# Moving the early dense weight loads of a hybrid encoder step from the recurrent stage into the input stage

**Profile.** The page is one execution under the profiler, slowest core; times in us unless marked ns, Lnnn a source line. Parts: engine busy times, 40 slices in busy tenths (PEclk is TensorE's granted clock), DMA queues, the critical chain, the costliest instruction groups (busy, mean ns, idle before and its releaser), DMA issues.

```text
span 605.8 us, 20192 instructions; the slowest of 8 cores (593.4 to 605.8 us)
## 1 busy us (share of the span) xinstructions
PE 549.7 (91%) x9212; PEld 496.9 (82%) x9212; DVE 263.3 (43%) x812; ACT 163.5 (27%) x411; POOL 1.6 (0%) x6
## 2 busy tenths in 40 slices
PE   4999887998997989989999999999999889778898
PEld 3788775775876777777879999999999779778898
DVE  2666999976665566675432211100003741111000
ACT  4500213116473464645413111100001323111000
POOL 0000000000000000000000000000000000000000
PEclk9899989999998899989999999999999978887888
DMA  8995411011118000002058999997886839998800
GB/s 200 338 320 165 81 25 26 6 41 40 33 17 286 36 6 4 3 5 73 7 151 304 311 344 346 347 336 265 271 273 237 277 122 315 334 328 295 278 11 10
DMA packets 35252, 104.02 MB, mean 172 GB/s; under 512 B 18144, under 2 KB 21568, under 8 KB 24032
## 3 DMA queue, kind: packets, MB, share of 16 engines
q1 hardware_dynamic: 25952, 98.07, 49.3%
q10 hardware_dynamic: 9152, 4.64, 3.1%
q0 software_dynamic: 64, 0.03, 0.0%
HBM read 100.16 MB, written 2.80 MB: 170 GB/s over the span
## 4 chain that ended last, share of the span: by engine, by line
PE 72%; DVE 13%; issue 5%; SPq 4%; DMA 3%; ACT 3%; ACTq 0%; DVEq 0%
PE PS L1089 23%; PE PS L1091 17%; PE PS L518 11%; SPq L426 3%; PE PS L811 2%; DMA XF<-in_xT 2%; PE PS L1024 2%; PE PS L830 1%; PE PS L735 1%; PE PS L709 1%; DMA XR<-in_xT 1%; PE PS L832 1%; PE PS L495 1%; PE PS L1103 1%; PE PS L849 1%
## 5 line engine op out<-in xcount | busy, mean ns | idle before, releaser
L2269 DVE TENSOR_TENSOR XR<-PS,XR 128x144 f32<-128x144 f32 (+1 forms) x32 | 8.6, 275 | 119.1 <-PE PS L1089 66.9
L2278 DVE SCALAR_TENSOR_TENSOR H<-PS,RSTD 128x144 f32<-128x144 f32 (+1 forms) x64 | 17.6, 275 | 92.8 <-PE PS L1089 49.7
L518 PE MATMUL PS<-XNB,WB 128*128 128x264 f32 (+1 forms) x192 | 43.5, 376 | 3.8 <-DVE Z L1667 3.8
L1574 ACT ACTIVATE H<-H 128x144 f32<-128x144 f32 (+1 forms) x64 | 18.9, 296 | 93.8 <-DVE H L2278 93.7
L518 PEld LDWEIGHTS PS<-XNB,WB 128*128 128x128 f32 x192 | 34.1, 199 | 9.7 <-issue 4.8
L518 PE MATMUL PS<-XNB,WR 128*128 128x264 f32 x128 | 30.8, 392 | 0.0
L1564 ACT ACTIVATE XG<-XR,PR 128x144 f32<-128x144 f32 (+1 forms) x24 | 9.5, 395 | 77.7 <-DVE XR L2269 77.7
L518 PEld LDWEIGHTS PS<-XNB,WR 128*128 128x128 f32 x128 | 23.7, 190 | 4.5 <-DVE Z L1667 0.3
L1425 ACT ACTIVATE TT<-PS 128x512 f32<-128x512 f32 (+1 forms) x40 | 20.4, 553 | 21.6 <-PE PS L832 21.2
L811 PE MATMUL PS<-TT,GM 64*64 64x64 f32 x640 | 24.8, 229 | 1.4 <-DVE TT L2128 1.4
L832 PE MATMUL PS<-TT,XM 64*64 64x64 f32 x640 | 24.1, 224 | 0.5 <-issue 0.4
(11 more groups left out here) (439 smaller groups left out, 1191.8 us busy)
## 6 DMA issues: line engine op xcount, KB each, us to landing
WB<-in_wd SPq DMA_DIRECT2D x24, 1024.0 KB, 7.7
RB<-in_wd SPq DMA_DIRECT2D x24, 1024.0 KB, 7.6
WR<-in_wd SPq DMA_DIRECT2D x12, 1024.0 KB, 8.1
XF<-in_wd SPq DMA_DIRECT2D x12, 1024.0 KB, 9.0
EX<-in_wd SPq DMA_DIRECT2D x6, 1024.0 KB, 9.8
WB<-in_w SPq DMA_DIRECT2D x4, 1024.0 KB, 20.1
XF<-in_xT SPq DMA_DIRECT2D x8, 264.0 KB, 8.8
WR<-in_w SPq DMA_DIRECT2D x2, 1024.0 KB, 12.2
```

The costliest lines, as they stand in the source:

```text
L518: last = mm(out, wt[:, k, wc], XNB[:, k, lo:hi], start=(k == 0), stop=(k == KT - 1))
L1574: fn(H[:, i, 0:n_cols], H[:, i, 0:n_cols], ACT.Square).then_inc(h_ready, 1)
L2278: stt(H[:, i, 0:n_cols], PS[:, bank, 0:n_cols], 0.0, RD[:, 0:n_cols], ALU.max, M).then_inc(tile_evac, 1)
```

**Old kernel.**

- median of 3 runs: 608.96 us
- profiled execution: 607.58 us, its span 605.8 us (slowest of 8 cores, 593.4 to 605.8)
- TensorE busy: 549.7 us (91% of the span)
- VectorE busy: 263.3 us (43%)
- ScalarE busy: 163.5 us (27%)
- chain that ended last: TensorE 72%, VectorE 13%, DMA 3%, issue of the YF loads by SyncE (L426) 3%
- bytes moved by DMA: 104.02 MB, 98.07 MB of them on the queue of SyncE
- mean granted TensorE clock, core 7: 0.940

**Task.**

```python
z = rms_norm(x, g) @ w_in                        # "input stage"
oa = rwkv7_mix(z[..., :A_COLS], ...)             # "recurrent stage"
ob = s5_mix(z[..., A_COLS:], ...)                # S5; ends with y * sigmoid(y @ w_glu)
x = x + concat([oa, ob]) @ ab_w_out              # "dense stage" from here: group out
x = x + square(relu(rms_norm(x, g) @ w1)) @ w2   # up0, dn0
q, k, v = split(rms_norm(x, g) @ w_qkv)          # key, q0, q1, val
x = x + attention(q, k, v, sinks) @ att_w_out    # ao
x = x + square(relu(rms_norm(x, g) @ w1)) @ w2   # up1, dn1
```

**Modification.** Slots 0 to 3 are now issued in the input stage, each by itself after units 6, 10, 12 and 14, between the Toeplitz transfers. Slots 4 to 8 are all issued at the end of the recurrent stage. Before, slots 0 to 4 were issued in three steps between the end of the input stage and the GLU, and 5 to 8 at its end. For that the ring's order is changed: slots 0 to 3 go to EX and WB[1..3], buffers that the input weights have left. XM, a tensor of the recurrent stage, lay over WB[1]; it is moved to memory that a later buffer of the ring (RB[3]) reuses.

```diff
-            XM = sb("XM", [P, 2, 4, 64], F32, c0)
...
+            XM = sb("XM", [P, 2, 4, 64], F32, c10)
...
-        ring = ([WR[:, 1], EX[:, :], XF[:, 0:SLOT], XF[:, SLOT:2 * SLOT], WR[:, 0]] + [WB[:, i] for i in range(4)]
+        ring = ([EX[:, :], WB[:, 1], WB[:, 2], WB[:, 3], WR[:, 1], XF[:, 0:SLOT], XF[:, SLOT:2 * SLOT], WB[:, 0], WR[:, 0]]
                 + [RB[:, i] for i in range(4)])
...
+            def load_slot(s):
+                if s >= RING:
+                    sp.wait_ge(tile_done, SLOT_END[s - RING])
+                sp.dma_start(ring[s % RING], wd[s]).then_inc(ring_in[s % RING], 16)
...
             sp.dma_start(WG, wglu).then_inc(glu_w_in, 16)
+            sp.wait_ge(unit_done, 6)
+            load_slot(0)
             toeplitz(0)
+            sp.wait_ge(unit_done, 10)
+            load_slot(1)
             toeplitz(1)
+            sp.wait_ge(unit_done, 12)
+            load_slot(2)
             toeplitz(2)
+            sp.wait_ge(unit_done, 14)
+            load_slot(3)
             toeplitz(3)
...
             sp.dma_start(XR[:, :, :], xT[:, :, D0:T]).then_inc(xr_in, 16)
...
             sp.wait_ge(unit_done, 2 * N_IN)
-            load_slot(0)
-            load_slot(1)
             sp.wait_ge(y5_done, 4)
-            load_slot(2)
-            load_slot(3)
-
             sp.wait_ge(glu_done, 4)
-            load_slot(4)
-
             sp.wait_ge(gh_done, 2 * NPAIR)
             sp.wait_ge(ro_done, NPAIR)
-            for s in range(5, 9):
+            for s in range(4, 9):
                 load_slot(s)
```

**Forecast.** The prediction took TensorE to set the pace where the change acts. It summed 1 us for XR, 1 for the unexplained gap and 0.5 for the clock to 2.5 us off 608.96, giving 606.5 us, range 603.2 to 609.6.

**Outcome.** New time over old: 0.9868, so faster.

The changed kernel takes 600.8 us, median of 6 runs; the kernel before, run beside it, 609.15 us. The ratio is 0.9868 with a 95% interval of 0.9824 to 0.9912. A repeat of the pair, on chip 2, gave 0.9859 (0.9778 to 0.9939); burst_shifted ran there too, and the other four experiments on chip 15, each beside the kernel before.

What follows compares the result with a forecast made beforehand.

Steps and rivals of the forecast that it cites:

- the stretch from 180 to 200 us: Early recurrent stage: TensorE busy only 14.71 of 20 us, at clock 0.85, while four weight slots load behind XR.
- the residual input XR, 1 us sooner: Recurrent stage, landing of XR: ahead of the slots in the queue, so expected only about 1 us sooner.
- the gap of 2.21 us that nothing in the profile explains: Inside the weight burst: taken for traffic that the burst delays, so about 1 us goes on average.
- the clock, of which 0.5 us was counted: Stretch 180 to 200 us: fewer gaps may raise the clock from 0.85, worth up to 2.2 us, 0.5 counted.
- the four slots at 180 us: Behind the load of XR: the change takes these 4 MB out of the 180 to 200 us stretch.
- the single loads in the input stage: Four loads between Toeplitz transfers, some 4.3 us each, DMA engines busy 0.20 of the time: counted as nothing.
- the fifth slot at the end: End of recurrent stage: five slots instead of four from about 308 us, taking 19 us, said to cost nothing.
- The rival, transfers for the S5 products held up by the loads: Input stage: each load delays them 4.3 us, about half reaching TensorE in one or two places; 611 us, slower 0.13.

Runs made afterwards that it cites:

- burst_shifted: Changed kernel with slots 0 to 3 again one burst behind XR, plus 32 tiny products at the very start; no ratio, norm starts at 326.8 us.

**Why the forecast was right in direction and wrong in size.**

The main cause of the gain is the weight traffic that left the recurrent stage. It had held up the blocks of TensorE's own program; TensorE ran dry for 1 to 2.5 us and then, on most cores, worked at half its clock for some us. The stretches below run from the first product of a pair of heads that needs XR to the same product of the next pair. With the four slots put back as a burst behind XR, and nothing else changed, the stretch from pair 0 to pair 1 went from 37.0 back to 41.1 us (42.0 us before the change), and the kernel took 0.994 of the time before (0.988 to 0.999), where the change takes 0.987 (0.982 to 0.991) and in a repeat 0.986; the intervals overlap, so the stretch is the firmer sign. With 128 instructions added far ahead, the gap moved by exactly 128 instructions on all eight cores, and in every gap of this kind before the change a packet of the queue for code ended 1.1 to 1.6 us before TensorE went on. That settles that it is a wait for code.

- **Right: TensorE sets the pace, and the stretch from 180 to 200 us is the weak one.** Its busy time there went from 14.71 to 19.47 us on core 7.
- **Right: the residual input XR, 1 us sooner.** It landed in 5.0 instead of 6.3 us on the mean core, and the stretch up to pair 0's first product with XR lost 1.7 us, 0.7 us more than forecast. A run in which the burst waited for XR still had XR waits of up to 3.3 us, so how much of this is the core's own burst stays open.
- **The step that was mis-sized: the gap of 2.21 us that nothing in the profile explains, of which 1 us was counted, and the clock, of which 0.5 us was counted.** Together 1.5 us; the stretch from pair 0 to 1 lost 4.6 us on the mean core. Before the change its gaps without a named cause, beside one of 1.45 us that both kernels have, summed to 2.1 us per core (17.1 us on eight cores), all gone. The clock is the rest: the time lost in this stretch to a clock of 0.50 went from 3.7 to 1.5 us. Of the 3.7 us, 1.7 stood behind the gaps for code, 0.9 behind the wait for XR and 1.1 behind that shared gap. The forecast did tie the clock to the gaps but took it for a fraction of them; on the mean core it came to 0.8 us for each us of gap, and waits for data cost it as well.
- **The step that was left out: the forecast reckoned only with the four slots at 180 us and gave the fifth, issued at about 277 us, no term at all.** Removing that one 1 MB load shortened the stretch from pair 2 to 3 by 2.6 us on the mean core (34.32 to 31.75 us). On core 0 it had cost a gap of 1.98 us and some 10 us at the clock's lower level, 37.4 us for a step that takes 31.9 us after. With this load alone moved to the end, and the burst left where it was, the stretch took 31.6 us (mean). Either error put right alone would have left the forecast inside its range (606.5 less 3.1 is 603.4, less 2.6 is 603.9 us); it took both.
- **Right to within a us: the single loads in the input stage and the fifth slot at the end cost nearly nothing.** The recurrent stage starts at 158.3 us against 157.9, in the repeat at 158.9. The rival, transfers for the S5 products held up by the loads, shows faintly: the wait of those products (L545) grew from 4.0 to 6.6 us on the mean core and was made up by shorter waits elsewhere, and in the repeat three cores waited 2.2 to 2.9 us for a transfer at L571. The step from pair 3 to the norm is 30.6 us as a median in every kernel; one core of the repeat took 39.2 us, after a wait for code of 1.05 us that came before its own loads.

In means over the cores: 1.7 + 4.6 + 2.6 us gained, 0.4 us lost from pair 1 to 2 and 0.4 us in the start, about 8 us at the first norm; the measured medians differ by 8.35 us. That the two agree so well is partly luck: to the end of the span the mean core of this profiled execution gained only 3.8 us (599.8 to 596.0), and that of the repeat 6.4 us (593.4).

Why the input stage bears the same loads: from 60 to 110 us TensorE needs 841 records (products and weight loads in the trace) in 50 us, so 256 of them, one block of code, last 15.2 us. From 150 to 180 us it is 1571 in 30 us, and 256 last 4.9 us. These two figures are worked out from counts in the trace before. That a block late by a few us is seen only in the second is an argument from these figures; how late the blocks came in the input stage was not measured.

**What to carry to other kernels.**

Bulk loads are not free because no product waits for their data. Put them where the engine with the long program consumes it slowly (few, long instructions), and keep them out of stretches of many short products, be it one load or four. A gap without a named cause inside a group of equal instructions, at the same one on all cores, is likely a wait for code: look whether a packet of the queue for code ends just before the engine goes on, and add instructions ahead to see whether the gap moves. Price it with the clock that it may cost afterwards: here from nothing to several us, 0.8 us for each us of gap on the mean core.

**What the hardware showed.**

- Gaps for code that follow each other stand 252 to 256 TensorE records apart in the trace (a few records can be missing from it), on every core behind the same instruction, and 128 added instructions move them by 128. In all 17 of them up to 312 us in the kernel before, TensorE went on 1.1 to 1.6 us after the end of a code packet.
- Behind a gap of 1 to 2.5 us the clock was often 0.50 for 3 to 10 us, in three cases for 17 to 24 us, with traffic or without. It is not certain: of the same two gaps of 1.45 us at L897 six cores after the change lost clock and two did not, and one core with 128 instructions added ahead stood still for 2.70 us and stayed at 1.00. The gaps at L897 stayed at their instruction when the 128 were added, so they are no waits for a block of code; their cause is open.
- Long products hide code blocks even at full traffic; in the trace before, core 7, TensorE is never idle here at 341 GB/s, with 1081 records in 66 us (256 last 15.6 us):

```profile
334.00:400.00 66.00, 66.00 (x541) 66.00 (x540) 10.83 (x33) 10.32 (x32) 0.00 (x0) 1.00 1.00 341
```

- The last stage has shorter products and the same traffic, and its largest wait is again one without a name. The row is of core 7 before; after it is 11.1 us, in the repeat 8.9 us. By its count, 4220 records from 500 to 606 us, 256 last 6.4 us. The kept traces show that these too are waits for code: they stand 254 or 255 records apart, all 69 gaps over 0.4 us on the eight cores before ended 1.2 to 1.6 us after a code packet, and with 128 instructions added ahead they stayed at the same count of records (14,888, 15,142 and 15,396 instead of 14,886, 15,140 and 15,394) and so moved off their instructions. They sum to 12.9 us on the mean core, before and after alike, more than this change gained. Whether less weight traffic there would remove them was not tried.

```profile
PE PS L1091 <- issue: 10.5, 8, 2.0
```
